# Unused products in TensorE's waits, another order at launch and in the output norms, and gate columns in steps over 15 attention units

## What was changed

It does these things:

- `keep_busy` issues products of a constant table, 128 columns wide, whose result nobody reads, into bank 0. They stand ahead of the first squares (10) and behind the mean squares of most norms (14 or 20, 28 behind those of a second-stack mixer's or network's output, 7 ahead of the first mixer).
- At the launch the norm's tables are loaded first, then x, and of the vectors only the first eight columns; the rest of them follows the third weight tile. ScalarE splits one tile instead of three before the first root. `norm` gets calls for low parts around the first reciprocal; the call ahead of it for all three, `low_parts(2)`, stays. A chain of small operations on a constant vector is moved behind the first mixer.
- The residual norm of the second stack adds a pair of tiles as soon as the pair behind it is scaled, instead of scaling all eight first. The output is stored in four parts.
- The gate columns are no longer issued whole: steps of three products, 7 in each of six units, 6 in each of nine, none in the last.

```diff
+GATE_STEPS = (7,) * 6 + (6,) * 9 + (0,)
+WAIT_LOAD, WAIT_FIRST, WAIT_NORM = 10, 20, 14
...
+def column_units(steps):
+
+    at = [u for u, n in enumerate(steps) for _ in range(n)]
+    return at[0::KT], at[KT - 1::KT]
...
+GATE_FIRST, GATE_LAST = column_units(GATE_STEPS)
...
+            sp.dma_start(tabs[:, 0:NORM_TAB], tables_in[:, 0:NORM_TAB]).then_inc(norm_tab_loaded, 16)
             sp.dma_start(x[:, :, :], x_in).then_inc(x_loaded, 16)
-            sp.dma_start(tabs[:, 0:NORM_TAB], tables_in[:, 0:NORM_TAB]).then_inc(x_loaded, 16)
-            sp.dma_start(vecs[:, :], vecs_in).then_inc(vecs_loaded, 16)
+            sp.dma_start(vecs[:, 0:KT], vecs_in[:, 0:KT]).then_inc(x_loaded, 16)
             for n in range(RAW):
                 sp.dma_start(w_raw[:, n, :], weights[n]).then_inc(w_full[n], 16)
                 if n == SPLIT - 1:
+                    sp.dma_start(vecs[:, KT:], vecs_in[:, KT:]).then_inc(vecs_loaded, 16)
                     sp.dma_start(tabs[:, NORM_TAB:], tables_in[:, NORM_TAB:]).then_inc(tabs_loaded, 16)
...
-            sp.wait_ge(out_ready, w.next(out_ready))
-            sp.dma_start(out, x[:, :, :]).then_inc(out_done, 16)
-            sp.wait_ge(out_done, w.next(out_done, 16))
+            for k in range(0, KT, 2):
+                sp.wait_ge(out_ready, w.next(out_ready))
+                sp.dma_start(out[:, k:k + 2, :], x[:, k:k + 2, :]).then_inc(out_done, 16)
+            sp.wait_ge(out_done, w.next(out_done, 16 * KT // 2))
...
-            pe.wait_ge(x_loaded, w.next(x_loaded, 32))
+            pe.wait_ge(norm_tab_loaded, w.next(norm_tab_loaded, 16))
...
+            def column_steps(count, each=None):
+
+
+                for k in range(count):
+                    if k % 2 == 0:
+                        b = pair_bank()
+                    n = slot()
+                    for kt in range(KT):
+                        if k == 0 and each is not None:
+                            pe.wait_ge(each, w.next(each))
+                        last = kt == KT - 1
+                        product(half(b, k % 2), n, kt, normed_hi(kt), normed_lo(kt), kt == 0, last,
+                                pair_full if last and k % 2 else None)
+                        if last:
+                            slot_done()
+                        yield
+
...
-            def mean_squares():
+            def keep_busy(count):
+
+                for _ in range(count):
+                    mm(half(0, 0)[:, 0:P], tab("mean_all"), tab("mean_all"))
+
+            def mean_squares(then=0):
                 for kt in range(KT):
                     pe.wait_ge(sq_ready, w.next(sq_ready))
                     mm(half(6, 0), tab("mean_all"), work[:, kt, :], kt == 0, kt == KT - 1,
                        stat_full if kt == KT - 1 else None)
+                keep_busy(then)
...
-                gate_bank = None
+                gate = column_steps(UNIT_GATES)
                 for u in range(units + 2):
                     if u < units:
                         scores(u)
-                    if u < UNIT_GATES:
-                        if u % 2 == 0:
-                            gate_bank = pair_bank()
-                        column(half(gate_bank, u % 2), sig=pair_full if u % 2 else None)
+                        for _ in range(GATE_STEPS[u]):
+                            next(gate)
                     if 1 <= u <= units:
                         turns(u - 1)
...
-            mean_squares()
+            keep_busy(WAIT_LOAD)
+            mean_squares(WAIT_FIRST)
             for l in range(DEPTH):
                 ffn(True, mod_cols if l else None)
                 mean_squares()
                 mod_cols()
+                keep_busy(WAIT_NORM // 2)
                 first_mixer(l)
-                mean_squares()
+                mean_squares(WAIT_NORM)
                 ffn(True)
                 mean_pair(l)
             for l in range(DEPTH):
                 if l:
-                    mean_squares()
+                    mean_squares(WAIT_NORM)
                 recurrent_nsa_mixer() if l == 0 else short_conv_mixer()
-                mean_squares()
-                mean_squares()
+                mean_squares(2 * WAIT_NORM)
+                mean_squares(WAIT_NORM)
                 ffn()
-                mean_squares()
+                mean_squares(2 * WAIT_NORM if l == 0 else 0)
...
-                    if u >= UNIT_GATES:
-                        return
-                    state["tile"] += 1
-                    high_parts(state["tile"] + 2)
-                    if u % 2:
-                        b, free = next_pair(0)
-                        for c in range(2):
-                            ins = act_f(gates[:, u - 1 + c, :], half(b, c), ACT.Identity,
-                                        bias=vec("b_in", l, 2 * KT + 2 * QT + u - 1 + c))
-                        ins.then_inc(free, 1)
+                    for k in range(UNIT_GATES):
+                        if GATE_FIRST[k] == u:
+                            state["tile"] += 1
+                            high_parts(state["tile"] + 1)
+                        if k % 2 and GATE_LAST[k] == u:
+                            b, free = next_pair(0)
+                            for c in range(2):
+                                ins = act_f(gates[:, k - 1 + c, :], half(b, c), ACT.Identity,
+                                            bias=vec("b_in", l, 2 * KT + 2 * QT + k - 1 + c))
+                            ins.then_inc(free, 1)
...
-                    norm(None, None, 2)
+                    norm(None, None, 0)
...
-            def norm(gain, shift=None):
-
+            def norm(gain, shift=None, first=False):
+
+                if first:
+                    low_parts(0)
                 dve.wait_ge(root_ready, w.next(root_ready))
                 v.reciprocal(rinv[:, :], rinv[:, :]).then_inc(dve_link, 1)
                 dve.wait_ge(dve_link, w.next(dve_link))
+                if first:
+                    low_parts(1)
...
-                for kt in range(KT):
-                    ins = v.scalar_tensor_tensor(work[:, kt, :], y[:, kt, :], gain[:, kt:kt + 1], rinv[:, :],
-                                                 ALU.mult, ALU.mult)
-                ins.then_inc(dve_link, 1)
-                dve.wait_ge(dve_link, w.next(dve_link))
-                for kt in range(0, KT, 2):
-                    ins = v.tensor_tensor(x[:, kt:kt + 2, :], x[:, kt:kt + 2, :], work[:, kt:kt + 2, :], ALU.add)
-                    if done is x_ready or kt == KT - 2:
-                        ins.then_inc(done, 1)
+                for kt in range(0, KT + 2, 2):
+                    if kt < KT:
+                        for k in (kt, kt + 1):
+                            ins = v.scalar_tensor_tensor(work[:, k, :], y[:, k, :], gain[:, k:k + 1], rinv[:, :],
+                                                         ALU.mult, ALU.mult)
+                        ins.then_inc(dve_link, 1)
+                    if kt:
+                        dve.wait_ge(dve_link, w.next(dve_link))
+                        v.tensor_tensor(x[:, kt - 2:kt, :], x[:, kt - 2:kt, :], work[:, kt - 2:kt, :], ALU.add
+                                        ).then_inc(done, 1)
...
-                    if u < UNIT_GATES:
+                    if u in GATE_FIRST:
...
                     low_parts(2)
-                    norm(vec("ffn1_norm", l, 0, KT))
+                    norm(vec("ffn1_norm", l, 0, KT), first=True)
+                    dve.wait_ge(vecs_loaded, w.next(vecs_loaded, 16))
                     first_vectors()
                 ffn_steps(fresh=l > 0)
                 first_mixer(l)
+                if l == 0:
+                    lam_vectors()
```

More of the change, by code:

```diff
@@ L338, in compression_operand @@
             yield lambda h: h[:, :, HALF_BLOCK:HALF_BLOCK + P], kcs[:, kind, :, 0:SEQ:2]
-        x_loaded = sem("x_and_norm_tables_loaded")
+        norm_tab_loaded = sem("norm_tables_loaded")
+        x_loaded = sem("x_and_first_norm_factors_loaded")
         vecs_loaded = sem("vectors_loaded")
@@ L1018, in first_vectors, with lam_exponential @@
                 act_f(c_act[:, :], vec("c", 0, 0, KT), ACT.Silu).then_inc(c_ready, 1)
+            def lam_exponential():
                 act.wait_ge(lam_ready, w.next(lam_ready))
@@ L1197, in first_mixer @@
                 heads(units, smax, 1, exponential, probs_t, lambda u: 4 * P, gate_columns)
+                if l == 0:
+                    lam_exponential()
                 high_parts(state["tile"] + 2)
@@ L1373, in short_conv_mixer @@
                     next_pair(wait=False)
+            act.wait_ge(norm_tab_loaded, w.next(norm_tab_loaded, 16))
             act.wait_ge(x_loaded, w.next(x_loaded, 32))
@@ L1416, in first_vectors, with lam_vectors @@
                 v.scalar_tensor_tensor(tiny[:, 0, :], lam, -1.0, lam, ALU.mult, ALU.max).then_inc(lam_ready, 1)
+            def lam_vectors():
+                lam = vec("lam", 0, 0, KT)
```

(1 more changed line is left out.)

## The computation

```python
def first_block(x, ...):
    for l in range(DEPTH):
        x = x + 0.5 * swiglu_ffn(rmsnorm(x, ffn1_norm[l]), ffn1_w_up[l], ffn1_w_down[l])
        x = x + mixer(rmsnorm(x, mix_norm[l]), w_in[l], b_in[l], ...)
        x = x + 0.5 * swiglu_ffn(rmsnorm(x, ffn2_norm[l]), ffn2_w_up[l], ffn2_w_down[l])
        x = rmsnorm(x, final_norm[l])
    return x
...
def mixer(h, ...):
    z = h @ w_in + b_in
    q, k, v, glu_in, gates = jnp.split(z, ...)
...
    g_attn, g_conv = jnp.split(jax.nn.sigmoid(gates), 2, axis=-1)
    return (g_attn * y_attn + g_conv * y_conv) @ w_out
...
def second_block(x, c, ...):
    for i in range(DEPTH):
        ...
        h = rms_norm(x, norm_mix_pre[i]) * (1.0 + sc_m) + sh_m
        y = mixer_ab(h, ...) if i % 2 == 0 else mixer_c(h, ...)
        x = x + (1.0 + g_m) * rms_norm(y, norm_mix_post[i])
        h = rms_norm(x, norm_ffn_pre[i]) * (1.0 + sc_f) + sh_f
        y = conv_ffn(h, ...)
        x = x + (1.0 + g_f) * rms_norm(y, norm_ffn_post[i])
    return x
```

## Baseline

| | |
|---|---|
| median of 3 runs | 2401.04 us (2396.2 to 2401.22) |
| profiled execution's own time | 2399.0 us |
| its span | 2397.2 us |
| TensorE products busy | 2293.8 us (96%) |
| VectorE busy | 1730.1 us (72%) |
| ScalarE busy | 1192.3 us (50%) |
| mean granted TensorE clock | 0.967 |
| the chain that ended last | TensorE 90%, VectorE 7%, ScalarE 2% |

### Profiler output for the unedited kernel

How to read it: one execution, slowest core, us unless ns; L and a number is a source line. 1 busy time by engine, 2 the same in 40 slices (tenths; PEclk the granted TensorE clock), 3 DMA queues, 4 the chain that set the end, 5 groups by cost and what they waited for, 6 DMA issues and landing times.

```text
span 2397.2 us, 45881 instructions
## 1 busy us (share of the span) xinstructions
PE 2293.8 (96%) x18202; PEld 2235.7 (93%) x18202; DVE 1730.1 (72%) x2838; ACT 1192.3 (50%) x1744; POOL 98.1 (4%) x196
## 2 busy tenths in 40 slices
PE   7999999999999999999999999989997999898997
PEld 7999999999999999999999999989886999797997
DVE  6666899867667866899867766776445767666666
ACT  5445444565445444454565444445454555435564
POOL 0000020000000000021000000000000000000000
PEclk9999999999999999999999999997799999899999
DMA  8775555245775876455324776443122555343552
GB/s 303 240 237 185 183 172 168 83 137 196 249 232 192 280 237 223 159 181 173 132 76 163 262 238 227 133 132 123 37 70 79 161 183 186 110 163 117 182 183 92
DMA packets 113503, 412.26 MB, mean 172 GB/s; under 512 B 13792, under 2 KB 13920, under 8 KB 112992
## 3 DMA queue, kind: packets, MB, share of 16 engines
q1 hardware_dynamic: 96192, 352.26, 43.7%
q0 software_dynamic: 16896, 56.64, 7.6%
q10 hardware_dynamic: 288, 1.57, 0.2%
HBM read 403.07 MB, written 1.05 MB: 169 GB/s over the span
## 4 chain that ended last, share of the span: by engine, by line
PE 90%; DVE 7%; ACT 2%; issue 1%; DMA 0%; SPq 0%; DVEq 0%; ACTq 0%
PE bank L512 89%; PE bank L691 1%; DVE arena L1646 1%; DVE w_lo L1448 1%; DVE rinv L1482 1%; DVE work L1543 1%; DMA w_raw<-weights 0%; ACT w_hi L1031 0%; DVE rinv L1540 0%; ACT arena L1338 0%; ACT h_hi L1061 0%; ACT rinv L1054 0%; DVE arena L1765 0%; DVE mod_w_buf L1728 0%; DVE arena L2032 0%
## 5 line engine op out<-in xcount | busy, mean ns | idle before, releaser
L512 PE MATMUL bank<-h_hi,w_hi 128*128 128x256 f32 x3840 | 1109.7, 290 | 37.1 <-ACT h_hi L1061 28.9
L512 PE MATMUL bank<-h_hi,w_lo 128*128 128x256 f32 x3840 | 1096.8, 287 | 0.0
L512 PE MATMUL bank<-h_lo,w_hi 128*128 128x256 f32 x3840 | 1068.8, 284 | 0.1
L1448 DVE TENSOR_TENSOR w_lo<-w_raw,w_hi 128x1024 fp32r<-128x1024 f32 x663 | 807.0, 1221 | 341.2 <-ACT w_hi L1031 335.7
L1031 ACT ACTIVATE w_hi<-w_raw 128x1024 fp32r<-128x1024 f32 x663 | 699.7, 1057 | 630.8 <-PE bank L512 626.9
L512 PEld LDWEIGHTS bank<-h_hi,w_hi 128*128 128x128 f32 x3840 | 750.8, 196 | 52.3 <-issue 40.5
L512 PEld LDWEIGHTS bank<-h_hi,w_lo 128*128 128x128 f32 x3840 | 751.0, 196 | 0.0
L512 PEld LDWEIGHTS bank<-h_lo,w_hi 128*128 128x128 f32 x3840 | 731.3, 193 | 2.0 <-DVE h_lo L1476 1.3
L512 PE MATMUL bank<-hid_hi,w_hi 128*128 128x256 f32 (+1 forms) x1168 | 331.3, 284 | 10.9 <-ACT arena L1264 3.1
L512 PE MATMUL bank<-hid_lo,w_hi 128*128 128x256 f32 (+1 forms) x1168 | 328.9, 282 | 0.0
L512 PE MATMUL bank<-hid_hi,w_lo 128*128 128x256 f32 (+1 forms) x1168 | 328.5, 281 | 0.0
(11 more groups left out here) (247 smaller groups left out, 1991.6 us busy)
## 6 DMA issues: line engine op xcount, KB each, us to landing
w_raw<-weights SPq DMA_DIRECT2D x663, 512.0 KB, 3.3
mod_w_buf<-mod_w POOLq DMA_DIRECT2D x96, 512.0 KB, 4.8
mod_w_buf<-arena POOLq DMA_DIRECT2D x96, 64.0 KB, 3.6
tabs<-shape_tables SPq DMA_DIRECT2D x1, 1682.0 KB, 14.3
work<-v_bias ACTq DMA_DIRECT2D x2, 768.0 KB, 4.4
x<-x_fm SPq DMA_DIRECT2D x1, 1024.0 KB, 4.8
out_fm<-x SPq DMA_DIRECT2D x1, 1024.0 KB, 3.9
vecs<-vectors SPq DMA_DIRECT2D x1, 712.0 KB, 7.4
```

The source lines that it names most:

```text
L512: ins = pe.matmul(o, lhs, rhs, start=start, stop=stop, skip_group_check=share)
L1448: v.tensor_tensor(w_lo[:, n % SPLIT, :], w_raw[:, n % RAW, :], w_hi[:, n % SPLIT, :].bitcast(F32), ALU.subtract).then_inc(lo_ready[n % SPL ...
```

## Forecast, written ahead of the run

TensorE was taken to bound the kernel, with only its waits and low clock able to give time back. The terms summed to about 29 us; less a few for remaining clock dips, this gave 2375 us, between 2365 and 2388.

## On the chip

New time over old: 1.0079, so slower.

The kernel became slower: 2419.6 us (median of 4 runs, 2418.82 to 2422.08) against 2401.13 us, a ratio of 1.0079 with a 95% interval of 1.0057 to 1.0101. The forecast was 2375 us.

What follows compares the result with a forecast made beforehand.

Steps and rivals of the forecast that it cites:

- spreading the gate products over more attention units: Last attention units: spread gate products fill them and may shorten the slow stretch behind; about 2.5 us a layer, 5 in all.
- the unused products hold the clock: Norm waits: unused products fill a wait without shortening it, so the work behind it starts at the full clock.
- the filled waits at the first stack's norms: Two norms of each first-stack layer, four sites: 1 to 2 us each, about 5.5 us.
- 12 us in the second stack: Three second-stack sites: mean products from 6.60 us to about 3; with first projections 3 to 6 us each, about 12.
- adding by pairs: Second-stack output norm: the interleaved norm itself ends its last sum no earlier.
- the low clock: TensorE's waits at norms: each such pause is followed by a stretch at the lower clock of 1.2 GHz.
- the launch: Kernel start: warm TensorE and constant vectors out of the way bring the second pair of columns about 5 us forward.
- The reciprocal: First norm at launch: root earlier, but the call making three low parts stays, so the reciprocal gains about 1 us.
- The store in four parts: Kernel end: storing the output in four parts gives 1 to 1.5 us.
- The way to slower that was named: Norms: clock falls despite unused products, which outlast waits and delay every norm some 2 us; about 2412 us; slower 0.03.

## Afterwards

### Why the prediction was wrong

**The main cause, and the step that failed: the gate columns.** The prediction took 5 us off for spreading the gate products over more attention units, by counting TensorE's products alone; what the same lines do to ScalarE's and VectorE's order it put at nothing. In the traces the two attention stages lost 33 us, and with whole columns put back the changed kernel took 2381.9 us in place of 2419.6, so the gate part cost 37.7 us. The cause isn't the spreading. In the same lines of the diff ScalarE splits the high part of a weight tile one tile ahead in place of two. The high part then stands in ScalarE's queue behind the exponential of the unit in which VectorE needs it; VectorE, waiting for it, holds back the taps (the convolution's multiply-adds, which need no weight) and the next score maximum, and the next exponential waits for that maximum. This loop takes 6.5 to 7.25 us a unit, while TensorE's own work takes about 5. VectorE waited 28.3 us for high parts in the units of layer 0, where it had waited for none. With that one number put back to two the kernel took 2373.0 us, with VectorE's taps moved ahead of the low part 2372.3 us, and the kernel before, whose columns are whole, took 2439.3 us with nothing but the shorter look-ahead, 42.5 us more than without it.

The Trainium skill says on the page "PSUM — Partial Sum Buffer", in the section "Engine vs sequencer instructions" that the queues of ScalarE and VectorE are strictly first in, first out. The trace agrees: VectorE stood still for 2.3 to 3.0 us in front of a low part until its high part came, with six taps behind it; put ahead of the low part, the taps ran in that time.

**The clock fell too, but it isn't a second half of the loss.** In layer 0's units TensorE's idle time grew by 9.7 us, and its busy time by 6.3 us for fewer instructions, as the granted clock fell from 1.00 to 0.90 between the waits. But no TensorE instruction stands in the chain that ended last there (in layer 1's units 9.7 us of it do), so the longer products took the place of idle time. The clock told only where the loop has ended, in the 80 instructions behind the units: with the loop cut, it was 1.00 again, and they took 11.09 us in place of 13.49.

**Right: the unused products hold the clock. Not all of the gain at the norms is theirs.** The prediction took off 5.5 us for the filled waits at the first stack's norms and 12 us in the second stack. In the traces these became 6.7 us (2.3 at each first mixer's norm, 1.0 at each second network's) and 12.2 us. Behind the first mixer's norm the granted clock was 1.00 in a window where it had been 0.50, and the mean products of an output norm took 3.8 us, where about 3 were forecast and 5.3 to 6.6 had been needed. But with whole columns the time was 0.9926 of the kernel before with the products and 0.9976 without: about 12 us for them, give or take 6, against 17.5 forecast. Two things in the traces stand between these sums.

The first is the output norm, whose adding by pairs the prediction put at nothing, as its last sum ends no earlier. It doesn't (7.45 us after the start of the reciprocal, and 7.58 before). But the first sum ends after 4.06 us in place of 5.77, and with the low clock TensorE's mean products take longer than the sums, so that their start counts: without any unused product the second stack's stages were still 4.6 us shorter than before, 4.5 of them behind output norms. What the products would give without the pairs was not run.

The second is that the low clock doesn't follow every wait, as the prediction had it. In the kernel before with the shorter look-ahead, which has no unused products, the granted clock stayed at 1.00 behind the 3.41 us of waiting at the second networks' norms, and their stages were the same 1.0 us shorter. So 1 us at such a norm can come without the products; with them the clock was 1.00 behind every norm in all four traces.

**Wrong in size: the launch.** The prediction took off 5 us, as the second pair of columns, which it saw begin at 31.15 us, was to come that much earlier. The launch and the first network together gained 0.14 us; in the other three traces with the new launch and the unused products they took from 0.4 us less to 1.4 us more than before. The line was misread: a pair has 48 products, and the 49th ran at 27.28 us. At 31.15 us stands the second pair's second column, behind 0.83 us of waiting for its low part. In the changed kernel the 49th product came at 27.98 us, and that second column at 31.00.

The reciprocal came 2.1 us later, not 1 us earlier. The root itself came 1.1 us earlier, with one tile split before it in place of three. But the other two high parts, behind the root, and their low parts, ahead of the reciprocal, now put 3.3 us between the two, which the prediction had named and sized too small. The root would have come earlier still, had not ScalarE's squares begun at 9.40 us in place of 5.97. Of these 3.4 us, 2.1 are the loads, as the small one of the first vectors, queued behind 1 MB of x, landed at 8.03 us, where the last one needed had landed at 5.95. The other 1.3 us are ScalarE's table load, which ran at 0.75 us before, during the loads, and now stands behind the wait for them. The unused products made good most of the delay or all of it: without them the launch and the first network took 222.0 us, 2.4 more than before.

**Right: the store.** The store in four parts was put at 1 to 1.5 us, and the stage from the last norm to the end is 1.66 us shorter.

**The way to slower that was named didn't come.** It was a clock that falls in spite of the unused products, with 2412 us. The slower time came from a queue that the prediction hadn't looked at. With the look-ahead of two the kernel took 2373.0 us, near the forecast of 2375, and 23.8 us less than the kernel before took beside it (26 were forecast). That is luck in part, as two misses go against each other: the spreading gave 3.9 us more than forecast (8.9 and 5), the launch 4.9 us less.

### What to carry to other kernels

When work of one engine is spread in finer steps, follow also the orders that the other engines' queues get with it: how far ahead each prepares, and what stands in its queue in front of that. Add up the loop from a wait to the same wait one turn later, over all engines; if it is longer than the bottleneck's own turn, the bottleneck waits, however well its own work is spread. Cut such a loop by preparing one turn earlier, or by putting work that needs nothing between the wait's cause and the wait.

### What the runs showed that I had not expected

Two cuts at different places of the loop gave the same time to 0.7 us (2373.0 and 2372.3), though in one of them ScalarE waited 26.7 us for TensorE. Spreading the columns, with the loop cut, gave more than the filled units: the 80 instructions behind the attention took 11.09 us in place of 14.41. And a stage whose instructions no kernel here changed took 327.3 to 331.9 us in seven traces, so a difference of 4 us there says nothing of a change: two of these kernels, the one before and the same with the shorter look-ahead, differ by 4.3 us there.
